# Weight rows of 19,712 bytes in place of 28,672 bytes, in DRAM and in the loads

## The chip, the cores and the metric

The kernel runs on all 8 cores of one Trainium2 chip, the same program on each, with other frames on each core and the same weights on all. Every core has its own copy of the weights in DRAM, and no core talks to another. The metric is the device time of the slowest core, in microseconds; three runs of the kernel before gave a median of 731.61 us (731.29 to 732.65).

## The reference

One layer of a streaming encoder on 256 prompt frames and 64 sample frames, all in fp32, with D = 2048. Each core takes 64 frames (three of the eight repeat others). Cut to what is computed:

```python
n1 = rmsnorm(h);  z = n1 @ w_in                     # 2048 x 6656 -> q | k | v | u | g_a | g_b
a = window_attention(q, k, v, ...) @ w_branch_a     # 1024 x 2048
b = (pool_mix(u) @ pool_group_w * scale) @ w_branch_b
h = h + (sigmoid(g_a) * a + sigmoid(g_b) * b) @ w_out
h = h + square(relu(rmsnorm(h) @ w_up)) @ w_down    # 2048 x 8192, 8192 x 2048
h = h + sigmoid(rmsnorm(h) @ w_ple_gate) * rmsnorm(p @ w_ple_proj)
y = rmsnorm(h)
```

With 64 frames to a core each weight is used once. All weights together are 242.2 MB, and each core reads them all.

## The kernel before

**One stream of weights.** All weight matrices are cut into blocks of 128 rows by 128 to 512 columns and laid one behind the other in the order of their use (`ORDER`: P, Q, KV, GA, U, GB, B, WA and WB, OUT, UP, DOWN, GATE). The stream is 128 partitions high and `COLUMNS` = 473,088 fp32 columns long: 462 slots of 1024 columns. In DRAM it lies in units of `UNIT` columns: all 128 rows of a unit lie one behind the other, so a unit is one contiguous piece (`weights[u * P:(u + 1) * P, ...]`). `UNIT` is 7 slots, 7168 columns, and a row of a unit is 28,672 bytes.

**Loads.** SyncE (SP) alone issues the weight loads (L318), in the order of the list `LOADS`, into the ring `raw` of 28 slots (`RING`). In the middle of the kernel a load is one whole unit, 3.67 MB, with rows of 28 KB. In the first 21 slots, and from 56 to 14 slots before the end, a unit is cut into a load of 3 slots and one of 4 (rows of 12 and 16 KB). The last 14 slots go in loads of 3, 2, 2, 2 and five times 1 slot. Load n waits until TensorE has used the slots whose place in the ring it takes: `used` counts slots, and `freed(n)` is the count that it needs. Each load has a semaphore of its own among 32, `raw_in`.

**Compute.** TensorE walks through the slots (`products`), with the 64 frames as the stationary side and the weights as the moving one. Ahead of each block it waits for the load in which the block's last column lies. Two blocks are taken at once in most stages, on the two halves of the array. Behind certain slots stand side jobs (`JOBS_AFTER`): ScalarE evacuates a panel, TensorE turns it, VectorE and ScalarE finish it. After the last slot comes the last gate panel, the final norm, and two stores of y.

Lines spoken of below: L318 is the weight load; L382 the wait of TensorE for a load; L396 the products of the stages P, Q and GATE; L401 those of KV and U; L416 and L417 the pairs of products of the other stages.

Of the kernel before, what the change touches and what calls it, by code (L numbers as in the profile page):

```python
# [32 lines left out]
PER_PAIR = KA // NPAIR  # L33
QUAD = 4 * T
PANEL = 512
UNIT = 7 * 1024
SLOT = 1024

GATE_PANELS = ((0, 512), (512, 512), (1024, 512), (1536, 256), (1792, 128), (1920, 128))
# [5 lines left out]
RING = 28 * SLOT  # L45
# [24 lines left out]
_at = 0  # L70
# [6 lines left out]
SLOTS = len(BLOCKS)  # L77
COLUMNS = SLOTS * SLOT
UNITS = COLUMNS // UNIT
assert _at == UNITS * UNIT  # L80

SMALL_FIRST = 21
TAIL = {-14: 3, -11: 2, -9: 2, -7: 2}
LOADS = []
while not LOADS or LOADS[-1][1] < COLUMNS:
    _begin = LOADS[-1][1] if LOADS else 0
    _at = _begin // SLOT
    if _at < SMALL_FIRST or SLOTS - 56 <= _at < SLOTS - 14:  # L90
        _n = 4 if _at % 7 else 3
    elif _at < SLOTS - 56:
        _n = 7
    else:
        _n = TAIL.get(_at - SLOTS, 1)
    LOADS.append((_begin, _begin + _n * SLOT))


WINDOWS = ()
LOAD_SEMS = 32  # L100


def load_with(column):

    return sum(begin <= column for begin, _ in LOADS) - 1


def gate_of(n):

    begin, end = LOADS[n]  # L110
    window = [w for left, w in WINDOWS if COLUMNS - begin <= left * SLOT]
# [3 lines left out]
def freed(n):  # L115

    return -(-(LOADS[n][1] - RING) // SLOT)

assert all(LOADS[n - LOAD_SEMS][1] <= freed(n) * SLOT for n in range(LOAD_SEMS, len(LOADS)))
assert all(begin // RING == (end - 1) // RING for begin, end in LOADS)
# [6 lines left out]
def halved(panel):  # L129

    return panel[0] in ("P", "Q", "B", "GATE") and columns(panel) > P
# [73 lines left out]
def encoder_step(nc, x, p_in, gains_in, consts, cache, hist, weights, y, kv_out, pool_out):  # L205
    ctx = ExitStack()
    with ctx:  # L207
# [3 lines left out]
        def sem(name):  # L211
            return ctx.enter_context(nc.semaphore(name))
# [39 lines left out]

        raw_in = [sem(f"raw_in{i}") for i in range(LOAD_SEMS)]
        x_in = [sem(f"x_in{i}") for i in range(2)]
# [40 lines left out]
        def landing(n):  # L295

            return raw_in[n % LOAD_SEMS], 16 * (n // LOAD_SEMS + 1)

        def bank(job):
            return side[JOB[job] % SIDES]  # L300
# [8 lines left out]
        def _(sp):  # L309
            def load(n):  # L310
                begin, end = LOADS[n]
                u, at = divmod(begin, UNIT)
                if freed(n) > 0:
                    sp.wait_ge(used, freed(n))
                gate = gate_of(n)
                if gate is not None:
                    sp.wait_ge(*landing(gate))
                nc.sync.dma_start(raw[:, begin % RING:begin % RING + end - begin],  # L318
                                  weights[u * P:(u + 1) * P, at:at + end - begin]).then_inc(raw_in[n % LOAD_SEMS], 16)

# [10 lines left out]
        def _(pe):  # L331
            seen = {}

            def need(s, v):
                if seen.get(id(s), 0) < v:
                    pe.wait_ge(s, v)
                    seen[id(s)] = v

            def stationary(stage, j, k):

                if stage == "P":
                    need(p_loaded, 16)
                    return p_raw[:, k * T:(k + 1) * T]
                if stage in WIDE:
                    need(x_ready[0], 1)
                    need(x_ready[1], 1)
                    return x_st[:, k * P:(k + 1) * P]
                if stage in ("Q", "GA", "GB"):
                    need(x_ready[0], 1)
                    return x_st[:, k * P + T:(k + 1) * P]  # L350
                if stage == "B":
                    need(*taken(("D", k // 4)))
                    st = d_st
                elif stage == "WA":
                    need(*taken(("O", 0)))
                    st = a_st
                elif stage == "WB":
                    need(*taken(("B", k // 4)))
                    st = b_st
                elif stage == "OUT":  # L360
                    need(mixed, k // 4 + 1)
                    st = st_b
                elif stage == "UP":
                    need(h_gain, k // 4 + 1)
                    st = st_a
                elif stage == "DOWN":
                    need(hid_ready, k // 4 + 1)
                    st = hid
                else:
                    need(h_gain, k // 4 + 5)  # L370
                    st = st_b
                return st[:, k * T:(k + 1) * T]

            def products(slot):
                blocks, i, at = BLOCKS[slot], 0, slot * SLOT
                while i < len(blocks):
                    stage, j, k, col, cols = blocks[i]
                    n, depth = ACC[stage, j], DEPTH[stage]
                    if (k == 0 or stage == "B") and n >= ACCS:
                        pe.wait_ge(evacuated, n - ACCS + 1)  # L380
                    taken_at_once = 4 if stage == "B" else 1 if stage in WIDE or halved((stage, j)) else 2
                    need(*landing(load_with(at + taken_at_once * cols - 1)))  # L382
                    w = raw[:, at % RING:at % RING + cols]
                    if stage == "B":

                        for c in range(2):
                            for rows, g in ((slice(0, T), 0), (slice(T, P), 1)):
                                from_ = at % RING + (2 * g + c) * cols
                                mm = nc.tensor.matmul(acc[n % ACCS][rows, 0:cols], stationary(stage, j, k + 2 * g + c),
                                                      raw[:, from_:from_ + cols], start=c == 0, stop=c == 1)  # L390
                        i, at = i + 4, at + 4 * cols
                        continue
                    if halved((stage, j)):

                        for rows, half in ((slice(0, T), 0), (slice(T, P), cols // 2)):
                            mm = nc.tensor.matmul(acc[n % ACCS][rows, 0:cols // 2], stationary(stage, j, k), w[:, half:half + cols // 2],  # L396
                                                  start=k == 0, stop=k == depth - 1)
                        i, at = i + 1, at + cols
                        continue
                    if stage in WIDE:  # L400
                        mm = nc.tensor.matmul(acc[n % ACCS][:, :], stationary(stage, j, k), w, start=k == 0, stop=k == depth - 1)  # L401
                        i, at = i + 1, at + cols
                        continue
                    if (stage, j) == LAST_GATE and k >= KD - TURNED:
                        if k == KD - TURNED:
                            pe.wait_ge(side_taken[JOB[LAST_GATE] % SIDES], JOB[LAST_GATE] // SIDES)
                            pe.wait_ge(turned, 1)
                        mm = nc.tensor.matmul(bank(LAST_GATE)[:, 0:T], w, st_a[:, k * T:(k + 1) * T], start=k == KD - TURNED,  # L408
                                              stop=False)
                        i, at = i + 1, at + cols  # L410
                        continue

                    tiled = depth - TURNED if (stage, j) == LAST_GATE else depth
                    first, last = k % depth == 0, k % depth == tiled - 2
                    w2 = raw[:, at % RING + cols:at % RING + 2 * cols]
                    nc.tensor.matmul(acc[n % ACCS][0:T, col:col + cols], stationary(stage, j, k), w, start=first, stop=last)  # L416
                    mm = nc.tensor.matmul(acc[n % ACCS][T:P, col:col + cols], stationary(stage, j, k + 1), w2,  # L417
                                          start=first, stop=last)
                    if (stage, j) == LAST_GATE and last:
                        mm.then_inc(tiled_done, 1)  # L420
                    i, at = i + 2, at + 2 * cols
                mm.then_inc(used, 1)
# [78 lines left out]
            for slot in range(SLOTS):  # L501
                products(slot)
                for job in JOBS_AFTER.get(slot, ()):
                    side_job(job)
# [377 lines left out]
```

## Time and profile before

| | |
|---|---|
| median of three runs | 731.61 us |
| profiled execution, from the first to the last instruction on the slowest core | 729.7 us |
| the eight cores | 727.3 to 729.7 us |
| TensorE busy | 560.1 us, 77% |
| VectorE, ScalarE busy | 64.6 and 68.1 us, 9% each |
| moved by DMA on that core | 245.07 MB, mean 336 GB/s |
| share of the chain that ended last: DMA | 76% |

The profile has the span of one execution and no time of its own beside it, so what lies around the span is read from the runs: 731.61 less 729.7 is 1.9 us. A megabyte here is a million bytes. In a timeline by slices, each digit is the busy share of an engine in tenths; 16 DMA engines serve each core. A packet is one row of a load or one write of a semaphore. A clock of 1.00 is TensorE at its full 2.4 GHz.

### The profile page before, as it was taken

The numbers are of one execution on the slowest core, as the hardware profiler recorded it, in microseconds if no ns is written. First come the engines' busy times: TensorE is split into PE (matmuls) and PEld (weight loads), VectorE is DVE, ScalarE is ACT, GpSimd is POOL, SyncE is SP. The second block draws the span as 40 slices with busy tenths as digits, with TensorE's granted clock in tenths as the row PEclk, the third lists the DMA queues.
The fourth block names the chain that finished last, engine by engine and source line by source line (L and its number), as shares of the span: only waits on it lengthen the run. The fifth ranks groups of instructions, "written<-read, shape, count | busy, mean of one in ns | idle before, by whom it ended". The sixth has DMA issues, their size and how long they took to land.

```text
span 729.7 us, 5748 instructions; the slowest of 8 cores (727.3 to 729.7 us)
## 1 busy us (share of the span) xinstructions
PE 560.1 (77%) x2561; PEld 220.6 (30%) x2561; DVE 64.6 (9%) x154; ACT 68.1 (9%) x136; POOL 9.4 (1%) x14
## 2 busy tenths in 40 slices
PE   1879899887878787887878767795686687766875
PEld 0434344333323232322222222231121122222544
DVE  1602100000001011100000000000000000000214
ACT  0402210001100010101100101000000000000102
POOL 0100000000000000000000000000000000000001
PEclk9999999978999899789988999988997898999898
DMA  8999999999999999999999999999999999999993
GB/s 246 338 351 339 336 349 349 346 336 348 347 342 345 347 345 336 348 349 340 347 349 333 347 336 347 347 340 345 351 337 344 344 339 344 335 350 344 350 339 128
DMA packets 13129, 245.07 MB, mean 336 GB/s; under 512 B 1616, under 2 KB 1744, under 8 KB 3248
## 3 DMA queue, kind: packets, MB, share of 16 engines
q1 hardware_dynamic: 12384, 243.08, 96.8%
q10 hardware_dynamic: 720, 1.63, 0.9%
q8 instruction: 20, 0.33, 0.2%
q14 instruction: 5, 0.04, 0.0%
HBM read 243.85 MB, written 0.85 MB: 335 GB/s over the span
## 4 chain that ended last, share of the span: by engine, by line
DMA 76%; PE 22%; SPq 1%; issue 1%; DVE 0%; ACT 0%; DVEq 0%
DMA raw<-in_weights 76%; PE acc L416 16%; PE acc L401 3%; PE side L497 1%; SPq L318 1%; PE acc L396 0%; PE acc L417 0%; PE side L457 0%; PE side L481 0%; DVE sig L778 0%; ACT z L554 0%; DVEq L207 0%; PE side L408 0%; DVE inv L632 0%; PE side L447 0%
## 5 line engine op out<-in xcount | busy, mean ns | idle before, releaser
L416 PE MATMUL acc<-raw,hid 128*64 128x512 f32 x256 | 130.1, 661 | 54.4 <-DMA raw<-in_weights 54.4
L416 PE MATMUL acc<-raw,st_a 128*64 128x512 f32 x256 | 133.8, 670 | 44.6 <-DMA raw<-in_weights 44.5
L417 PE MATMUL acc<-raw,st_a 128*64 128x512 f32 x256 | 133.9, 671 | 0.0
L417 PE MATMUL acc<-raw,hid 128*64 128x512 f32 x256 | 130.0, 661 | 0.0
L416 PEld LDWEIGHTS acc<-raw,hid 128*64 128x64 f32 x256 | 36.7, 152 | 142.6 <-DMA raw<-in_weights 71.2
L416 PE MATMUL acc<-raw,x_st 128*64 128x512 f32 x128 | 65.6, 656 | 12.1 <-DMA raw<-in_weights 12.1
L416 PEld LDWEIGHTS acc<-raw,st_a 128*64 128x64 f32 x256 | 35.8, 151 | 125.2 <-issue 77.8
L417 PE MATMUL acc<-raw,x_st 128*64 128x512 f32 x128 | 65.7, 657 | 0.0
L497 PEld LDWEIGHTS side<-pair,z 128*128 128x128 f32 x324 | 43.7, 208 | 36.5 <-issue 36.5
L497 PE MATMUL side<-pair,z 128*128 128x64 f32 x324 | 48.8, 298 | 0.4
L416 PE MATMUL acc<-raw,st_b 128*64 128x512 f32 (+1 forms) x94 | 38.0, 550 | 11.7 <-DMA raw<-in_weights 11.6
L401 PE MATMUL acc<-raw,x_st 128*128 128x512 f32 x96 | 44.2, 608 | 0.3 <-DMA raw<-in_weights 0.3
L554 ACT ACTIVATE z<-acc,fac 128x512 f32<-128x512 f32 (+2 forms) x32 | 19.9, 623 | 227.7 <-PE acc L417 201.6
L417 PE MATMUL acc<-raw,st_b 128*64 128x512 f32 (+1 forms) x94 | 38.0, 550 | 0.0
L554 ACT ACTIVATE z<-acc 128x512 f32<-128x512 f32 (+1 forms) x22 | 11.9, 539 | 275.0 <-PE acc L417 260.0
L417 PEld LDWEIGHTS acc<-raw,hid 128*64 128x64 f32 x256 | 36.7, 152 | 0.0
L417 PEld LDWEIGHTS acc<-raw,st_a 128*64 128x64 f32 x256 | 35.9, 151 | 0.0
L396 PE MATMUL acc<-raw,st_b 128*64 128x256 f32 (+1 forms) x256 | 30.2, 395 | 7.3 <-DMA raw<-in_weights 4.2
L416 PEld LDWEIGHTS acc<-raw,x_st 128*64 128x64 f32 x128 | 17.2, 147 | 48.1 <-issue 35.8
L401 PEld LDWEIGHTS acc<-raw,x_st 128*128 128x128 f32 x96 | 17.8, 194 | 23.6 <-issue 21.3
L396 PEld LDWEIGHTS acc<-raw,st_b 128*64 128x64 f32 x256 | 18.5, 151 | 18.1 <-issue 7.6
L721 DVE TENSOR_TENSOR hid<-act_of 128x256 f32<-128x256 f32 x16 | 6.8, 425 | 184.3 <-ACT act_of L598 184.3
(116 smaller groups left out, 304.7 us busy)
## 6 DMA issues: line engine op xcount, KB each, us to landing
raw<-in_weights SPq DMA_DIRECT2D x55, 3584.0 KB, 34.8
raw<-in_weights SPq DMA_DIRECT2D x9, 2048.0 KB, 34.4
raw<-in_weights SPq DMA_DIRECT2D x10, 1536.0 KB, 31.8
raw<-in_weights SPq DMA_DIRECT2D x3, 1024.0 KB, 38.5
raw<-in_weights SPq DMA_DIRECT2D x5, 512.0 KB, 34.6
xt<-in_x ACTq DMA_DIRECT2D x2, 512.0 KB, 11.5
out_y<-sig SPq DMA_DIRECT2D x2, 256.0 KB, 2.2
con<-in_consts SPq DMA_DIRECT2D x1, 256.0 KB, 8.0
```

Of the source, the lines that this page charges most:

```text
L318: nc.sync.dma_start(raw[:, begin % RING:begin % RING + end - begin], weights[u * P:(u + 1) * P, at:at + end - begin]).then_inc(raw_in[n % ...
L396: mm = nc.tensor.matmul(acc[n % ACCS][rows, 0:cols // 2], stationary(stage, j, k), w[:, half:half + cols // 2], start=k == 0, stop=k == de ...
L401: mm = nc.tensor.matmul(acc[n % ACCS][:, :], stationary(stage, j, k), w, start=k == 0, stop=k == depth - 1)
L416: nc.tensor.matmul(acc[n % ACCS][0:T, col:col + cols], stationary(stage, j, k), w, start=first, stop=last)
L417: mm = nc.tensor.matmul(acc[n % ACCS][T:P, col:col + cols], stationary(stage, j, k + 1), w2, start=first, stop=last)
L497: mm = nc.tensor.matmul(out[:, c * T:(c + 1) * T], z_of(n)[:, c * P:(c + 1) * P], pair[:, :], start=job != LAST_GATE, stop=True)
L554: nc.scalar.activation(z_of(n)[:, 0:cols], acc[n % ACCS][:, 0:cols], ACT.Copy, scale=scale).then_inc(evacuated, 1)
L721: nc.vector.tensor_tensor(quad(hid, j), of, of, ALU.mult).then_inc(hid_ready, 1)
```

## The change

The same stream of columns lies in DRAM in units of 77 * 64 = 4928 columns. A row of a unit is 19,712 bytes, 77 times 256 bytes; 4928 divides the stream (96 units). Ring, slots, order of the work and number of semaphores stay. The loads are cut anew by `cuts()`: at every unit; at half a unit in the first 21 slots and in the stretch from 56 to 14 slots before the end; at each turn of the ring, since a load must not run over its end; and in the last 14 slots at the same slots as before. There are 133 loads in place of 82: 66 of 4928 columns, 27 of 2464, and 40 pieces between 192 and 4480 columns. Since a slot or a pair of blocks can now lie in two loads or more, TensorE waits for each load from the one that holds the first column to the one that holds the last.

```diff
-UNIT = 7 * 1024
+UNIT = 77 * 64
...
-SMALL_FIRST = 21
-TAIL = {-14: 3, -11: 2, -9: 2, -7: 2}
-LOADS = []
-while not LOADS or LOADS[-1][1] < COLUMNS:
-    _begin = LOADS[-1][1] if LOADS else 0
-    _at = _begin // SLOT
-    if _at < SMALL_FIRST or SLOTS - 56 <= _at < SLOTS - 14:
-        _n = 4 if _at % 7 else 3
-    elif _at < SLOTS - 56:
-        _n = 7
-    else:
-        _n = TAIL.get(_at - SLOTS, 1)
-    LOADS.append((_begin, _begin + _n * SLOT))
+FRONT = 21 * SLOT
+BACK, LAST = COLUMNS - 56 * SLOT, COLUMNS - 14 * SLOT
+TAIL = (0, 3, 5, 7, 9, 10, 11, 12, 13, 14)
+
+
+def cuts():
+
+    whole = range(0, COLUMNS, UNIT)
+    halves = [at + UNIT // 2 for at in whole if at < FRONT or BACK <= at + UNIT // 2 < LAST]
+    turns = range(0, COLUMNS, RING)
+    return sorted({*whole, *halves, *turns, *(LAST + n * SLOT for n in TAIL)})
...
+CUTS = cuts()
+LOADS = list(zip(CUTS, CUTS[1:]))
...
-                    need(*landing(load_with(at + taken_at_once * cols - 1)))
+                    for n_in in range(load_with(at), load_with(at + taken_at_once * cols - 1) + 1):
+                        need(*landing(n_in))
```

On SyncE, at the start of the program, the kernel before issues p, the constants, and seven weight loads that wait for nothing; the later ones wait for `used`:

```order
L322 DMA con<-in_consts 128x512
L318 DMA raw<-in_weights 128x3072
L318 DMA raw<-in_weights 128x4096
L318 DMA raw<-in_weights 128x3072
L318 DMA raw<-in_weights 128x4096
L318 DMA raw<-in_weights 128x3072
L318 DMA raw<-in_weights 128x4096
L318 DMA raw<-in_weights 128x7168
L318 DMA raw<-in_weights 128x7168 [waits used] x54
```

The changed kernel, at the same place:

```order
L322 DMA con<-in_consts 128x512
L318 DMA raw<-in_weights 128x2464 x10
L318 DMA raw<-in_weights 128x4032
L318 DMA raw<-in_weights 128x896 [waits used]
L318 DMA raw<-in_weights 128x4928 [waits used] x5
L318 DMA raw<-in_weights 128x3136 [waits used]
L318 DMA raw<-in_weights 128x1792 [waits used]
L318 DMA raw<-in_weights 128x4928 [waits used] x5
```

The first turn of the ring is filled by 11 loads in place of 7, and each later turn by 7 in place of 4, two of them pieces at the turn's end and start.

On TensorE, in the stage UP, the first products of a panel; a load of the kernel before serves seven pairs between two waits (`raw_in` is the semaphore of a load, `evacuated` that of the accumulator's reader):

```order
L416 MATMUL acc<-raw,st_a 64x512 [waits raw_in29,evacuated]
L417 MATMUL acc<-raw,st_a 64x512
L497 MATMUL side<-pair,z 128x64 [waits evacuated,side_taken1]
L497 MATMUL side<-pair,z 128x64 x3
L416 MATMUL acc<-raw,st_a 64x512
L417 MATMUL acc<-raw,st_a 64x512
L416 MATMUL acc<-raw,st_a 64x512
```

In the changed kernel, whose lines for these are one higher, the same place, and the next wait four or five pairs on:

```order
L417 MATMUL acc<-raw,st_a 64x512 [waits raw_in17,evacuated]
L418 MATMUL acc<-raw,st_a 64x512
L498 MATMUL side<-pair,z 128x64 [waits evacuated,side_taken1]
L498 MATMUL side<-pair,z 128x64 x3
L417 MATMUL acc<-raw,st_a 64x512
L418 MATMUL acc<-raw,st_a 64x512
L417 MATMUL acc<-raw,st_a 64x512
L418 MATMUL acc<-raw,st_a 64x512
L417 MATMUL acc<-raw,st_a 64x512
L418 MATMUL acc<-raw,st_a 64x512
L417 MATMUL acc<-raw,st_a 64x512
L418 MATMUL acc<-raw,st_a 64x512
L417 MATMUL acc<-raw,st_a 64x512 [waits raw_in18]
```

No product is moved, added or left out; only the waits stand at other products, and there are more of them.

## Rows read from the trace of the kernel before

**Rows 1.** Spans and granted clock: two of the eight cores, and both dies.
```profile
core 0: 729.7 us, clock 0.907
core 1: 727.3 us, clock 0.889
...
die 0 (median of its cores): 728.3 us, clock 0.895
die 1 (median of its cores): 728.8 us, clock 0.892
```
**Rows 2.** The page's 40 slices of 18.2 us: DMA busy, rate.
```profile
DMA  8999999999999999999999999999999999999993
GB/s 246 338 351 339 336 349 349 346 336 348 347 342 345 347 345 336 348 349 340 347 349 333 347 336 347 347 340 345 351 337 344 344 339 344 335 350 344 350 339 128
```
**Rows 3.** The page's chain that ended last, by engine.
```profile
DMA 76%; PE 22%; SPq 1%; issue 1%; DVE 0%; ACT 0%; DVEq 0%
```
**Rows 4.** Who waited for whom: us in total, times, longest.
```profile
PE acc L416 <- DMA raw<-in_weights: 131.2, 52, 5.0
...
PE acc L396 <- DMA raw<-in_weights: 26.9, 7, 15.3
```
**Rows 5.** Waits of SyncE's queue: us in total, times, longest.
```profile
SPq L318 <- PE acc L417: 561.1, 65, 14.9
SPq L318 <- PE acc L396: 64.5, 7, 19.0
SPq L318 <- PE acc L401: 36.7, 3, 16.5
```
**Rows 6.** The weight load's line: ns min/median/max of an issue, us to landing.
```profile
L318 SPq DMA_DIRECT2D raw<-in_weights x82: 327/328/5169, 1.6 to 693.6; - x82
...
DMA to landing us min/median/max: 13.6/34.7/47.0
```
**Rows 7.** Stretches of core 0: us, busy (count), clock, DMA share, GB/s last.
```profile
0.00:8.00 8.00, 0.00 (x0) 0.00 (x0) 0.17 (x1) 1.28 (x1) 1.15 (x5) 1.00 0.62 103
8.00:40.00 32.00, 21.86 (x123) 11.34 (x124) 13.61 (x25) 7.78 (x14) 4.58 (x3) 1.00 1.01 346
...
710.00:720.00 10.00, 8.35 (x122) 6.94 (x123) 3.50 (x10) 1.87 (x5) 1.35 (x2) 1.00 0.65 230
720.00:729.70 9.70, 3.19 (x30) 2.39 (x26) 4.54 (x15) 2.56 (x6) 0.66 (x2) 0.70 0.16 57
```
**Rows 8.** The middle and the stretch behind it, core 0, then core 1.
```profile
80.00:640.00 560.00, 442.64 (x1830) 161.35 (x1830) 26.98 (x65) 43.67 (x79) 0.00 (x0) 0.90 1.00 344
640.00:700.00 60.00, 42.25 (x236) 18.27 (x234) 5.34 (x14) 3.41 (x6) 0.85 (x1) 0.94 0.99 346
...
80.00:640.00 560.00, 449.41 (x1822) 161.96 (x1822) 26.98 (x65) 41.72 (x77) 0.00 (x0) 0.88 1.00 344
640.00:700.00 60.00, 44.60 (x246) 18.86 (x244) 5.34 (x14) 3.41 (x6) 0.85 (x1) 0.90 1.00 345
```
**Rows 9.** Queue q1 in 80 to 640, 640 to 700, 700 to 712 us: packets, MB, share.
```profile
q1 hardware_dynamic: 7655, 192.03, 99.7%
...
q1 hardware_dynamic: 1656, 20.73, 99.2%
...
q1 hardware_dynamic: 698, 4.10, 98.8%
```
**Rows 10.** The same answer's total line for 700 to 712 us.
```profile
DMA packets 699, 4.12 MB, mean 343 GB/s; under 512 B 77, under 2 KB 77, under 8 KB 335
```
**Rows 11.** Queue q1 over the whole span, from the page.
```profile
q1 hardware_dynamic: 12384, 243.08, 96.8%
```

## The prediction

> **What bounds the kernel now.** I read the cores first: the two dies differ by 0.5 us at the same clock [rows 1], so the profile is of an undisturbed run and every core tells the same. The chain of waits comes next: three quarters of it are weight loads, the rest products that run while a load is in flight [rows 3]. The waits agree. TensorE waits 131.2 us in front of L416 and 26.9 us in front of L396 for weights, 158 us together [rows 4]. SyncE in its turn waits for TensorE in front of its loads, 561.1, 64.5 and 36.7 us [rows 5]. That looks like a circle, but it only says that the ring is full: a load is asked for as soon as its place is free, and lands 34.7 us later at the median [rows 6], in the middle over three loads' worth of time (a load of 3.67 MB at 344 GB/s takes 10.7 us). So the DMA queues always hold work. The slices show that: DMA is at 9 tenths or more from the second slice to the last but one [rows 2], and in the middle the share is 1.00 [rows 8]. The kernel is a stream of 242.2 MB with a start of 8 us, in which 103 GB/s flow [rows 7], and an end in which the rate falls to 230 and then 57 GB/s [rows 7]. Between 8 and 712 us, 704 us, the stream flows at 343 to 346 GB/s [rows 7, 8, 10]. Its time is bytes over rate. A change to how the bytes lie is worth what it does to the rate; nothing else in it can move the end by more than a microsecond or two.
>
> **The change part by part.** The sum is made against the span of 729.7 us; the median of the runs is 1.9 us above it, and a difference in the span is taken over to 731.61 as it stands.
>
> Bytes: the same 242.2 MB. No term.
>
> SyncE issues 51 more loads. One takes 0.328 us at the median [rows 6], 16.7 us in all, spread over 700 us, against waits of 662 us [rows 5] that hide them. The issue can take as long as 5.169 us [rows 6], but with some 30 us of loads in flight even ten of that size would not empty a queue. At the start 11 loads fill the ring in place of 7: four more issues, 1.3 us, while the first landing takes 13.6 us [rows 6]. Cost zero; without the cover of the full ring it would be 16.7 us at most.
>
> TensorE waits at more places. Nothing is queued behind the new waits but its own products, and those who wait for the products are the evacuations and SyncE's next load. A load of 4928 columns is used 4.8 slots at a time in place of 7, so on the whole products start a little sooner after the landing and free the ring sooner. With 158 us of waits for weights to absorb it [rows 4], the gain or loss is zero on the path. The last nine steps of a few slots end where they did, three of them cut once more; what follows the last landing, some 10 us [rows 7], stays. A cut more could cost or save a few tenths; I take zero.
>
> Packets: a load is 128 rows and 16 writes of its semaphore, 144 packets, so 51 loads bring 7344 more to the 12,384 of the queue [rows 11]. Whether that costs anything can be read off, because the kernel before already has short rows at both ends. From 640 to 700 us the loads have rows of 12 and 16 KB, 14.3 KB on average. The queue moved 20.73 MB in 1656 packets there, 80 to the megabyte, against 192.03 MB in 7655 packets, 40 to the megabyte, in the middle [rows 9]. If a packet cost time that binds, the rate would be lower there. It is higher: 346 and 345 GB/s on the two cores shown against 344, and likewise on the other six (345 or 346 there, 344 in the middle) [rows 8]. The first 32 us of the stream, with short rows too, run at 346 [rows 7]. The mean of 345.5 is 0.44% above 344. The changed kernel has 133 times 144 = 19,152 packets for 242.2 MB, 79 to the megabyte, as many as that stretch.
>
> How much of the 0.44% to take? If packets to the megabyte were the measure, all of it, over the 600 us from 40 to 640 us: -2.6 us. If the bytes of a row are the measure, a step from 28.7 to 19.7 KB is 0.45 of the step to 14.3 KB, counted in rows to the megabyte (50.7 less 34.9, over 69.8 less 34.9): 0.20% of 600 us, -1.2 us. If the stretches differ for another reason, such as the stage, nothing. I take -1.2, the middle one. For the ends, where rows go from 14.3 to 9.9 KB, I take nothing: from 700 to 712 us, with rows of 8 KB and less, the rate is 343 [rows 10] and shows no further gain.
>
> Starts of rows: nothing in the trace before has a row that begins off a multiple of 4 KB, so this term is bounded from both sides by the nearest rows, the slices between the second and the last but one [rows 2]. The best, 351 GB/s, held through 600 us in place of 344 gives 600 * (344/351 - 1) = -12.0 us; the worst, 333, gives 600 * (344/333 - 1) = +19.8 us. Both are far. The slices scatter about 344 on every side, and the trace shows all eight cores at the same 344 in the middle, which speaks for a shared limit of the memory and not for a collision of addresses that would strike at random. I take zero.
>
> Sum: 0 + 0 + 0 - 1.2 + 0 = -1.2 us. Span 728.5, median 731.61 - 1.2 = 730.4 us.
>
> A rule that speaks against the change: the Trainium skill, "DMA: Bandwidth & Descriptors", section "How a descriptor splits into AXI transactions", says that a read must begin at a multiple of 256 bytes, and that a row that begins elsewhere fetches the bytes ahead of it for nothing. A row of 19,712 bytes is 77 such pieces and loses nothing, but the second half of a unit begins 9856 bytes in, 38 pieces and a half. By the page that is 4 more beats of 32 bytes to 308, 1.3%, on the 14 loads of 2464 columns that begin there, 17.7 MB. As an estimate from that page, 0.23 MB or 0.7 us would be added, and the median would be 731.1. No run here shows it so far.
>
> **The rivals.** First, spread addresses (faster). Rows of 28,672 bytes are 7 times 4096, so every row begins at the same place within a block of 4 KB, and whatever rows the 16 engines read at once, they begin alike. Rows of 19,712 bytes are 77 times 256, and begin at 16 different places of a block. If the memory now loses time because engines meet at one place in it, the rate rises. For it: slices of 349 to 351 exist [rows 2], so the stream can go faster than its mean. Against it: a load lasts 10.7 us and nothing keeps the engines in step. Price: halfway to the best slice, 347.5 GB/s, 600 * (344/347.5 - 1) = -6.0 us, 725.6 us. The Trainium skill, "HBM Reference", section "Access", puts a core's share at about 358 GB/s when both cores of a pair stream; at that rate the estimate for the 600 us would be -23 us. No row here shows a slice above 351.
>
> Second, a price on every packet (slower). The engines' share is 99.7% in the middle [rows 9], so a fixed cost of a packet adds if the engines are the limit and not the memory. For it: from 700 to 712 us, at 170 packets to the megabyte (698 over 4.10 MB [rows 9]), the rate is 343 in place of 346. That is 0.9% of 12 us, 0.1 us on 16 engines, over 370 packets more than at 80 to the megabyte: 4.5 ns each. For 7344 packets on 16 engines: 459 * 4.5 ns = 2.1 us, 733.7 us. Against it: doubling the packets from 40 to 80 cost nothing [rows 8, 9]. It decides as soon as a packet costs more than the 1.2 us of the forecast over 459, 2.6 ns.
>
> Third, cut blocks (slower). A row that begins and ends within a 4 KB block reads that block in two parts at both ends, at two times or from two engines, and the memory loses what it gained by whole blocks. For it: 28 KB rows read only whole blocks, and nothing in the trace shows what parts cost. Against it: the rows of a unit lie one behind the other, so the other part of a block is always read by the same load, within its 10 us. Price: a little under halfway to the worst slice, 340 GB/s, 600 * (344/340 - 1) = +7.1 us, 738.7 us.
>
> Fourth, that nothing at all happens: the short-row gain is not the rows' doing, 731.6 us. I count it with the forecast, as no run could part it by 1.2 us.
>
> **How the numbers follow.** A run of this kernel can tell about 0.2%, 1.5 us, from no change; faster begins below 730.15 and slower above 733.07. Forecast with the fourth case 0.45, range 728.5 to 732.5: of this 0.18 faster, 0.26 same, 0.01 slower. Spread addresses 0.25, all faster. Price on packets 0.17: 0.03 same, 0.14 slower. Cut blocks 0.13, slower. Sum: faster 0.43, same 0.29, slower 0.28. The range over the cases is 724 to 737.5: it leaves out the lower part of the first rival and most of the third, under 0.2 together.
>
> **What would show it.** The windows of 80 to 640 us: 344.7 GB/s by the forecast, 347.5 by the first rival, under 343.3 by the second, 340 by the third, on all cores alike. The start of 8 us and the end after the last landing should stand as they are; if the stream's rate is the same and the time is not, I am wrong about the ends. DMA share should stay at 1.00; below 0.99 in the middle, SyncE's issues or the ring would be at fault, which I have put at nothing. TensorE's waits for weights should rise or fall with the rate and not by themselves.

## The result and the profile after

The changed kernel takes 738.24 us at the median of four runs (737.79 to 739.54), against 731.75 us of the kernel before on the same chip: a ratio of 1.0082, 95% interval 1.0066 to 1.0099. It is slower by 6.0 us by the ratio, 6.5 by the medians. The forecast was 730.4 us, the range ended at 737.5. In the profiled execution the slowest core took 735.9 us in place of 729.7 [rows 1], and the cores lie further apart, 731.4 to 735.9 us. TensorE's granted clock does not explain it: in this execution it was lower on one die, and the cores of that die end 1.5 us earlier at the median.

```profile
die 0 (median of its cores): 734.8 us, clock 0.891
die 1 (median of its cores): 733.3 us, clock 0.854
```

The page of the changed kernel: DMA busy and rate in 40 slices of 18.4 us, the packets, queue q1, and the chain by engine, to be held against [rows 2, 3, 11].

```profile
DMA  8999999999999999999999999999999999999993
GB/s 240 336 345 339 343 338 347 331 347 335 345 341 345 339 344 344 340 345 347 341 343 344 338 343 346 339 343 345 338 344 339 345 340 340 337 338 339 338 340 110
DMA packets 20473, 245.08 MB, mean 333 GB/s; under 512 B 2432, under 2 KB 3072, under 8 KB 6112
...
q1 hardware_dynamic: 19728, 243.08, 96.8%
...
DMA 79%; PE 19%; DVE 0%; issue 0%; SPq 0%; DVEq 0%; ACT 0%
```

The same bytes flow in 7344 more packets, and the last seven full slices, where before 335 to 350 stood, now read 337 to 340. The queues are as full as they were: the DMA digits stay at 9.

Stretches of core 0 of the changed kernel (columns as in [rows 7]: the last three are clock, DMA share and GB/s):

```profile
8.00:40.00 32.00, 20.72 (x120) 10.26 (x121) 13.74 (x25) 8.00 (x14) 4.24 (x2) 1.00 1.00 345
80.00:640.00 560.00, 450.48 (x1833) 163.68 (x1833) 27.02 (x65) 43.00 (x78) 0.00 (x0) 0.87 1.00 343
640.00:700.00 60.00, 41.82 (x238) 16.06 (x234) 5.33 (x14) 3.42 (x6) 0.85 (x1) 0.97 1.00 340
710.00:720.00 10.00, 9.29 (x123) 7.13 (x121) 2.11 (x5) 1.34 (x4) 0.85 (x1) 0.99 0.77 272
```

Queue q1 in two stretches of core 1, 80 to 640 us and 640 to 700 us (packets, MB, share of 16 engines), against [rows 9]:

```profile
q1 hardware_dynamic: 12833, 191.55, 99.8%
...
q1 hardware_dynamic: 2546, 20.38, 99.4%
```

So the loss is spread over the stream, and thickest at its two ends. Taken over all eight cores, the megabytes of q1 between 80 and 640 us are 192.20 on average before and 191.29 after, 0.91 less or 2.7 us at 343 GB/s. From 640 to 700 us they are 20.71 and 20.33, 0.38 less or 1.1 us, a fall of 1.8%: precisely in the stretch whose short rows I had read as a sign that short rows are cheap. The first 80 us have 0.31 MB less, 0.9 us; from 8 to 40 us the mean rate of the cores falls from 348 to 342 GB/s. By 700 us 4.7 us are gone: 7.45 MB are left to move on average where 5.84 were. The rest of the 6.2 us by which the slowest core's span grew comes behind 700 us, in short loads, and the cores end 4.5 us apart in place of 2.4. What follows the last landing of weights is as long as before, 9.7 and 9.6 us on the slowest core.

The waits tell that nothing but the stream has changed. SyncE's queue, TensorE's waits for weights, and the line of the load (ns min/median/max of an issue, then us to landing), on core 3:

```profile
SPq L318 <- PE acc L418: 549.7, 102, 11.0
SPq L318 <- PE acc L397: 51.7, 12, 8.4
SPq L318 <- PE acc L402: 26.1, 3, 8.9
```

```profile
PE acc L417 <- DMA raw<-in_weights: 118.2, 61, 5.8
...
PE acc L397 <- DMA raw<-in_weights: 29.0, 14, 14.7
```

```profile
L318 SPq DMA_DIRECT2D raw<-in_weights x133: 327/328/9501, 1.6 to 707.6; - x133
...
DMA to landing us min/median/max: 13.0/34.8/41.5
```

628 us of waits against 662 [rows 5], 0.328 us for an issue, 34.8 us to landing against 34.7 [rows 6]: the ring is full as before. TensorE waits 147 us in place of 158 [rows 4]; its clock was lower on this core (0.882 against 0.907) and it was busy 579.0 us in place of 560.1. One issue of 9.5 us passed without a dent in the DMA digits.

### The profile page after: what moved, and what is told of

Same layout as the page of the kernel before. It is cut to its first block, busy times and chain, and to the rows that moved or that the text cites. A ratio compares the mean times of both kernels' runs of the same rounds, so it can differ in the third digit from the quotient of the medians.

```text
span 735.9 us, 5807 instructions; the slowest of 8 cores (731.4 to 735.9 us)
## 1 busy us (share of the span) xinstructions
PE 579.0 (79%) x2561; PEld 222.2 (30%) x2561; DVE 64.8 (9%) x154; ACT 68.3 (9%) x136; POOL 9.4 (1%) x14
## 4 chain that ended last, share of the span: by engine, by line
DMA 79%; PE 19%; DVE 0%; issue 0%; SPq 0%; DVEq 0%; ACT 0%
DMA raw<-in_weights 79%; PE acc L417 13%; PE acc L402 2%; PE side L498 2%; PE acc L397 1%; PE acc L418 0%; PE side L494 0%; PE side L467 0%; SPq L318 0%; PE side L458 0%; PE side L473 0%; PE side L482 0%; DVE sig L779 0%; DVEq L207 0%; PE side L409 0%
## 5 line engine op out<-in xcount | busy, mean ns | idle before, releaser
L417 PE MATMUL acc<-raw,hid 128*64 128x512 f32 x256 | 137.0, 685 | 54.8 <-DMA raw<-in_weights 54.8
L417 PE MATMUL acc<-raw,st_a 128*64 128x512 f32 x256 | 146.2, 724 | 30.4 <-DMA raw<-in_weights 30.4
L418 PE MATMUL acc<-raw,st_a 128*64 128x512 f32 x256 | 146.3, 725 | 0.0
L418 PE MATMUL acc<-raw,hid 128*64 128x512 f32 x256 | 137.0, 685 | 0.0
L417 PEld LDWEIGHTS acc<-raw,st_a 128*64 128x64 f32 x256 | 38.1, 160 | 119.9 <-issue 80.4
L498 PEld LDWEIGHTS side<-pair,z 128*128 128x128 f32 x324 | 45.5, 216 | 37.0 <-issue 37.0
L498 PE MATMUL side<-pair,z 128*128 128x64 f32 x324 | 51.1, 307 | 0.1
L418 PEld LDWEIGHTS acc<-raw,st_a 128*64 128x64 f32 x256 | 38.1, 160 | 0.0
L397 PE MATMUL acc<-raw,st_b 128*64 128x256 f32 (+1 forms) x256 | 27.5, 358 | 11.7 <-DMA raw<-in_weights 11.7
L417 PE MATMUL acc<-raw,b_st 128*64 128x512 f32 x32 | 20.4, 769 | 3.8 <-DMA raw<-in_weights 3.8
## 6 DMA issues: line engine op xcount, KB each, us to landing
raw<-in_weights SPq DMA_DIRECT2D x66, 2464.0 KB, 34.7
```

The source lines that it names most:

```text
L498: mm = nc.tensor.matmul(out[:, c * T:(c + 1) * T], z_of(n)[:, c * P:(c + 1) * P], pair[:, :], start=job != LAST_GATE, stop=True)
```

## The experiments

The kernel before is timed beside every set of runs. It takes 730 to 743 us from one set to another, mostly on other chips, but once 736.4 and once 730.2 us on what is listed as the same chip. So each run is read by its ratio to the kernel before in its own set, and ratios of different sets are compared with more caution. One percent is 7.3 us. Every kernel here computes the whole step.

### Do the starts of rows cost, or the packets?

The changed kernel, with rows at a pitch of 5120 columns:

```diff
+PITCH = 5 * 1024
...
-    weights = stream.reshape(P, UNITS, UNIT).transpose(1, 0, 2).reshape(UNITS * P, UNIT)
+    weights = np.zeros((UNITS * P, PITCH), np.float32)
+    weights[:, :UNIT] = stream.reshape(P, UNITS, UNIT).transpose(1, 0, 2).reshape(UNITS * P, UNIT)
```

> The changed kernel, its 133 loads and 4928-column rows as they are, but each row lies in DRAM at a pitch of 5120 columns (20,480 bytes), so that rows begin at multiples of 4 KB again (the 192 columns behind a row are never read). Theory S (where rows start costs the rate): back to about the time before, 731.7 us, middle at 344 GB/s. Rival P (a price on every packet or load: 51 loads, 7344 packets more): stays at 738.2 us, since it has the same packets.

Measured: 1.0171 (1.0146 to 1.0195). Neither theory had this. With every whole row back on a multiple of 4 KB the kernel is slower still, by nearly a percent, with the same packets. So something costs time that is neither in the packets nor healed by 4 KB starts: the place of the rows. As the run adds gaps too, it does not settle alone what the starts are worth; the run with 256 bytes in front, below, does.

The kernel before, with `PITCH = UNIT + 64` in the same way:

> The kernel before with its 82 loads and 28 KB rows, but rows at a pitch of 28,928 bytes, 28 KB and 256 bytes more, so that rows begin off multiples of 4 KB. Theory S: about 736 to 739 us, the middle below 343 GB/s. Rival P: 731.7 us as before.

Measured: 1.0030 (1.0015 to 1.0044). Between the two: a small loss. But this run changes two things, the start of the rows and the gap of 256 bytes between them.

The kernel before, with each unit of the middle in two loads:

```diff
-        _n = 7
+        _n = 4 if _at % 7 else 3
```

> The kernel before with every unit of the middle cut into a load of 3 and one of 4 slots, as at its ends: 137 loads of 12 and 16 KB rows, all beginning at multiples of 4 KB, in place of 82. Theory S: 731.7 us, or up to 2.6 us less if short rows are faster. Rival P: 55 loads more at the price seen (6.5 us for 51 loads): 738.7 us.

Measured: 1.0017 (1.0003 to 1.0031), 1.3 us for 55 more loads. Far less than the 7 us of a theory that puts all on the loads, and more than nothing.

The changed kernel with its halves cut at a multiple of 256 bytes:

```diff
-    halves = [at + UNIT // 2 for at in whole if at < FRONT or BACK <= at + UNIT // 2 < LAST]
+    halves = [at + 38 * 64 for at in whole if at < FRONT or BACK <= at + 38 * 64 < LAST]
```

> The changed kernel with units cut at column 2432 in place of 2464, so that also the 14 second halves begin at multiples of 256 bytes. If the 128 bytes by which they miss one cost the end its rate (340 GB/s in 640 to 700 us against 346 before), that stretch comes back to 343 or more and 1 us is saved, 737.2 us. If not, 738.2 us.

Measured: 1.0091 (1.0060 to 1.0121), the same as the changed kernel within the intervals. The 0.7 us that the prediction drew from the Trainium skill ("DMA: Bandwidth & Descriptors", section "How a descriptor splits into AXI transactions") for halves that begin 128 bytes off is not to be seen; an effect that small could hide in the interval.

### Does the distance between rows cost, or their odd length?

The changed kernel with `PITCH = 7 * 1024`, its loads as they are:

> The changed kernel, its 133 loads as they are, with rows at a pitch of 28,672 bytes, as in the kernel before (the 2240 columns behind each row are never read). Theory L (the distance between rows in DRAM decides): ratio to before 1.002, as for the halved loads at that pitch. Rival R (rows that are no multiple of 4 KB long, and their small pieces, are what costs, wherever they begin): 1.008 or more. Theory P alone stays at 1.002.

Measured: 1.0116 (1.0093 to 1.0139). Theory L and theory P both had 1.002 and fall; rival R holds so far.

The kernel before with `PITCH = 8 * 1024`, and with `PITCH = 9 * 1024`:

> The kernel before, 82 loads, 28 KB rows at a pitch of 32 KB, a power of two; 4 KB behind each row are never read. Theory L: clearly slower than before, ratio 1.01 or more, as 16 engines then read at the same place of a large power of two. Rival R: 1.000.

Measured: 1.0054 (1.0038 to 1.0070). Theory L asked for 1.01 or more and rival R for 1.000; neither has it.

> The kernel before, 28 KB rows at a pitch of 36 KB, an odd multiple of 4 KB; 8 KB behind each row are never read. Theory L with only powers of two bad: 1.000. A theory by which gaps between rows cost (a unit is no longer one contiguous piece): 1.005 or more here and in the run with 32 KB. Rival R: 1.000.

Measured: 1.0037 (1.0022 to 1.0053). At 32 and at 36 KB the kernel is slower alike, within the intervals, so a power of two is not what matters here. The theory of gaps asked for 1.005 or more in both; at 36 KB that is just inside the interval. Rows with a gap behind them are slower in all five cases, by 0.3 to 0.5% on the kernel before and by 0.3 and 0.9% on top of the changed kernel. A gap also moves the next row further off, and no run here parts the two.

The changed kernel with units of 6 slots:

```diff
-UNIT = 77 * 64
+UNIT = 6 * 1024
```

> The changed kernel's code with units of 6 slots (6144 columns, rows of 24,576 bytes): contiguous units, rows that begin and end at multiples of 4 KB, loads of 6 slots in the middle, cut at the turns of the ring, and of 3 slots at the ends. Theory R: 1.001. Theory L: between 1.000 and 1.015, by how the pitch of 24 KB falls.

Measured: 1.0084 (1.0061 to 1.0107). With this one rival R falls: no row is odd, none begins or ends off 4 KB, there are no gaps and only 107 loads, and it loses as much as the change. Its stretches on core 2 (344, 346 and 343 GB/s in the kernel before [rows 8, 10]):

```profile
80.00:640.00 560.00, 470.12 (x1814) 171.26 (x1814) 26.58 (x66) 44.87 (x87) 0.00 (x0) 0.82 1.00 340
640.00:700.00 60.00, 45.37 (x216) 16.45 (x212) 5.12 (x14) 3.34 (x7) 0.00 (x0) 0.90 0.99 330
700.00:712.00 12.00, 7.70 (x65) 4.53 (x66) 1.87 (x4) 1.09 (x2) 0.85 (x1) 1.00 1.00 320
```

The rate falls most, to 330 and 320, where the loads take only part of a unit's row.

### Units of other sizes

The kernel before once more, for its trace:

> The kernel before, once more, for a trace on the same chip as the other three. Ratio 1.000; its middle (slots 42 to 406) gives the time per slot against which theirs stands.

Measured: 0.9995 (0.9981 to 1.0008). Over its eight cores q1 moved 192.96 MB between 80 and 640 us; in the first set it was 192.20. Two sets of the same kernel thus differ by 0.76 MB, nearly as much as the change takes away, so megabytes are compared within one set only.

The kernel before with units cut into 5 and 2 slots (`_n = 2 if _at % 7 else 5`):

> The kernel before with each unit of the middle cut into a load of 5 slots and one of 2 (rows of 20 and 8 KB at the pitch of 28 KB), 137 loads. Theory T (the uneven small pieces that the turn of the ring cuts are what costs): 1.004 or more. Theory U (units that are smaller, so that 128 rows together are a shorter piece of DRAM, are what costs): 1.002, as for the cut into 3 and 4.

Measured: 1.0038 (1.0022 to 1.0055), 2.8 us for 55 more loads. Its interval overlaps that of the cut into 3 and 4, so the two may be one price of about 0.3%, and theory T isn't shown. By 700 us 0.94 MB less have moved than in the trace of the kernel before in this set, 2.7 us; but 0.21 of them are lost behind 640 us, where the edit changes nothing, so single traces differ by that much.

The kernel before with `UNIT = 14 * 1024`, loads unchanged:

> The kernel before with units of 14 slots: the same 82 loads of the same rows, but rows at a pitch of 57,344 bytes, two loads (or four) to a unit of 7.3 MB. Theory U, if bigger units are better still: 0.996 to 0.999. Theory U, if what counts is that a load is one contiguous piece: 1.003 or more. Theory T: 1.000.

Measured: 1.0131 (1.0107 to 1.0154). Here loads, packets, row lengths and starts within 4 KB are those of the kernel before, and only the place of the rows in DRAM differs: two rows read one after the other are 56 KB apart in place of 28, and half of each is left for the next load. That alone costs 9.6 us. By 700 us 2.27 MB less have moved than in the trace of the kernel before in this set, 6.6 us; the rest is lost behind. Core 1 (the last three again clock, DMA share and rate). From 712 to 720 us it still streams at 308 GB/s, where the cores of the kernel before, in the first set, had only 128 to 197 left:

```profile
80.00:640.00 560.00, 444.50 (x1809) 161.51 (x1806) 25.95 (x62) 43.27 (x78) 0.00 (x0) 0.88 1.00 341
...
712.00:720.00 8.00, 6.35 (x56) 3.50 (x52) 2.10 (x5) 0.86 (x2) 0.85 (x1) 1.00 0.88 308
```

Units of 3.5 slots, each load one whole unit:

```diff
-UNIT = 77 * 64
+UNIT = 7 * 512
...
-    halves = [at + UNIT // 2 for at in whole if at < FRONT or BACK <= at + UNIT // 2 < LAST]
...
-    return sorted({*whole, *halves, *turns, *(LAST + n * SLOT for n in TAIL)})
+    return sorted({*whole, *turns, *(LAST + n * SLOT for n in TAIL)})
```

> Units of 3.5 slots: rows of 14,336 bytes, each load one contiguous unit of 1.84 MB, eight to a turn of the ring and so no cuts at the turns, 139 loads, only the last 14 slots in smaller ones. Theory U: 1.008 or more, the units being smaller still than 19.7 KB times 128. Theory T: 1.002. If every load's start in the unit counts (a load that is a whole unit is best): under 1.002.

Measured: 1.0057 (1.0039 to 1.0075), 4.2 us for 57 more loads, each of them contiguous but those of the last 14 slots. It is less than theory U asked for: smaller units are not worse in step with their size.

### The price of a packet

The changed kernel once more:

> The changed kernel once more, for a trace on the same chip as the other three. Ratio 1.008.

Measured: 1.0076 (1.0053 to 1.0100), on another chip.

The kernel before, with the middle loaded slot by slot:

```diff
-        _n = 7
+        _n = 1
```

> The kernel before, each unit of the middle loaded slot by slot: 412 loads in place of 82, rows of 4 KB at the pitch of 28 KB. Theory P, linear in loads at the 2 to 3 us seen for 55 more: 330 more loads cost 12 to 18 us, ratio 1.016 to 1.025. Rival (no price on a load, only on the place of rows): under 1.005.

Measured: 1.0305 (1.0280 to 1.0330), 22.5 us for 330 more loads. This is above the 12 to 18 us of theory P; its rival, no price at all, falls by far more. Core 3, 80 to 640 us, and q1 in that stretch:

```profile
80.00:640.00 560.00, 429.83 (x1759) 124.45 (x1757) 25.34 (x61) 40.33 (x74) 0.00 (x0) 0.98 1.00 328
...
q1 hardware_dynamic: 50416, 183.59, 99.4%
```

50,416 packets in place of 7655, and 328 GB/s in place of 344, with the DMA share still at 1.00 and TensorE at a higher clock than before. 330 loads are 47,520 packets, 2970 for each of 16 engines: 22.5 us over 2970 is 7.6 ns for a packet. The run changes one thing more: each load reads a seventh of every row and leaves the rest for later. So 7.6 ns may hold some cost of place. The records of single packets in the trace of the kernel before speak for the packets. The commonest duration of a row is 159 ns for 4096 bytes, 309 for 8192, 460 for 12,288, 611 for 16,384 and 1062 for 28,672: 150.5 ns for each 4 KB and 8.5 ns on top. A write of a semaphore, 4 bytes, takes 9 ns.

With 8.5 ns taken off every packet, what is left can be held against the bytes. These are means over the packets of all eight cores, summed from their records, in ns for each 4096 bytes:

| | all | packets' 8.5 ns | the rest |
|---|---|---|---|
| before, 80 to 640 us | 190.4 | 1.4 | 189.0 |
| after, 80 to 640 us | 191.4 | 2.3 | 189.1 |
| before, 640 to 700 us | 188.7 | 2.8 | 185.9 |
| after, 640 to 700 us | 192.7 | 4.3 | 188.4 |
| slot by slot, 80 to 640 us (another set) | 198.9 | 9.6 | 189.3 |

In the middle of the changed kernel the packets' fixed time accounts for the whole loss, 0.5% of 560 us or 2.8 us, as far as such a sum can tell: it takes for granted that none of the 8.5 ns is made up for elsewhere. From 640 to 700 us it accounts for 0.5 of 1.1 us, and something else comes on top.

Units of 14 KB rows, two to a load in the middle:

```diff
...
+                to = raw[:, begin % RING:begin % RING + end - begin]
+                if end - begin == UNIT:
+                    two = weights[2 * u * P:2 * (u + 1) * P, :].rearrange("(b p) c -> p b c", p=P)
+                    nc.sync.dma_start(to.rearrange("p (b c) -> p b c", b=2), two).then_inc(raw_in[n % LOAD_SEMS], 16)
...
```

> Units of 14,336-byte rows, as in the run that was at 1.0057, but in the middle one load takes two units, 128x2 rows: 84 loads, the rows as many and as long as there. If a load has the price (its issue and its 16 semaphore writes): the middle as before, ratio 1.002 from the ends. If a row has the price or the layout: 1.005 to 1.006.

Measured: 1.0099 (1.0075 to 1.0123). With as many rows as the run at 1.0057 and 55 loads fewer it should have been no slower; it is slower by 0.4%. The two runs come from different sets. So fewer loads buy nothing here, and what is left to cost is the order of the addresses: by the access pattern (`p b c`), each row is now followed by one from another unit, 1.8 MB away. This is the second run, beside that with 56 KB, in which the order of places in DRAM is what got worse.

The changed kernel without halves in the back (`if at < FRONT`):

> The changed kernel without the cut at half a unit between 56 and 14 slots before the end: 124 loads. That stretch took 65.1 us against 63.6 before. If the halves cost (more loads, or half rows read and half left for later): 63.8 us there, and 1 to 1.5 us less in all than the changed kernel, ratio 1.0065. If the pitch costs: 65 us and 1.008.

Measured: 1.0079 (1.0056 to 1.0103), no different from the changed kernel beside it (1.0076). The nine halves there are not where the loss sits. What they cost is under what this run can tell; in the traces q1 moves 0.18 MB more from 640 to 700 us without them, 0.5 us.

### The start of rows by itself

The kernel before, with the weights behind 256 bytes in DRAM:

```diff
+        weights = weights[64:64 + UNITS * P * UNIT].rearrange("(r c) -> r c", c=UNIT)
...
+    weights = np.concatenate([np.zeros(64, np.float32), weights.reshape(-1)])
```

> The kernel before, with 256 bytes in front of the weights in DRAM: the same 82 loads, 28 KB rows at a pitch of 28 KB without gaps, but every row, and every cut of a row, begins 256 bytes behind a multiple of 4 KB. If the start of rows is what the changed kernel still loses by: 2 to 3 us slower, ratio 1.003 to 1.004. If not: 1.000, and the rest of its loss lies in the distance of rows and the length of contiguous pieces.

Measured: 1.0009 (0.9997 to 1.0022). The interval takes in no change and goes up to 1.6 us. Every row is moved 256 bytes against the kernel before, and begins and ends inside a block of 4 KB if the rows before began at one. That by itself is not what costs 6 us, and gains nothing either. All rows still begin alike here; starts that are spread over a block, as in the changed kernel, are only in runs that change more.

Rows of 56 KB, loaded whole:

```diff
-UNIT = 7 * 1024
+UNIT = 14 * 1024
...
-        _n = 7
+        _n = 7 if _at % 14 else 14
```

> Units of 14 slots, in the middle loaded whole: 55 loads in place of 82, rows of 56 KB, contiguous, 3888 packets fewer. By the packets' price of 7.6 ns: 243 * 7.6 ns = 1.8 us less, ratio 0.9975. Against it: half the ring is one load, so SyncE asks for the next one only when TensorE is through with 14 slots; if TensorE at its lower clock isn't through in 21 us, the queues run dry, DMA share under 0.99 and a ratio above 1.00. The ends, cut at the pitch of 56 KB, may cost what they did in the run with the same units and loads of 7 slots (3.7 us in the last 14 slots).

Measured: 1.0337 (1.0310 to 1.0364). The try at a version that beats both fails, in the way named against it. Core 7, DMA busy and rate in slices of 18.9 us, and the middle:

```profile
DMA  8999949879999989999999989999999999999994
GB/s 255 335 362 341 344 172 334 291 256 334 338 340 310 321 304 328 341 340 341 341 346 343 347 325 338 343 341 340 341 340 341 343 343 350 324 354 346 337 336 164
...
80.00:640.00 560.00, 438.32 (x1768) 163.18 (x1768) 29.18 (x70) 44.88 (x87) 0.00 (x0) 0.83 0.96 327
```

In the sixth slice the queues run half empty (4 tenths, 172 GB/s) and the share of the middle is 0.96: with half the ring in one load, SyncE asks too late. From 94 to 114 us TensorE is busy without a break (20.00 of 20 us), the DMA share is 0.56, and SyncE's longest wait for TensorE there is 38.7 us. This is what a stall by the ring looks like, and the changed kernel has none of it.

## Why the prediction was wrong

**What bounds the kernel** held. The stream of weights sets the time, the time behind its last landing stayed, and the loss shows as rate, at a DMA share of 1.00. SyncE's 51 issues cost nothing that shows, and neither do TensorE's waits: they fell while the rate fell, where the prediction had them move together.

**The step on packets failed**, and with it the forecast. I read that packets are free from one stretch: 345.5 GB/s between 640 and 700 us with 80 packets to the megabyte, against 344 in the middle with 40 [rows 8, 9]. That stretch differs in more than its rows, and a difference of 0.44% in it was taken for a law, with the sign that pleased. The table above shows what it hid: the packets' time doubles there, from 1.4 to 2.8 ns for each 4 KB, and the rest falls by more, from 189.0 to 185.9; why, stays open. The run with 330 more loads gives 7.6 ns for a packet. By it the changed kernel's 7344 packets, 459 for an engine, cost 3.5 us, where the sum has -1.2. At smaller steps the price is less sure: 55 more loads cost 1.3 and 2.8 us, and 57 in other units 4.2, where 7.6 ns would give 3.8; so the 51 loads may cost 1.2 to 3.8 us. In the trace of the cut into 5 and 2 slots the packets' 8.5 ns add 1.3 ns for each 4 KB and the rest falls by 1.1 (against the kernel before in its set, 80 to 640 us), so a packet's time can be made up for in part. The second rival had the mechanism and the sign, at 4.5 ns, 2.1 us and 733.7 us, and its mark, a middle under 343.3 GB/s, is what came: 342 or 343 on every core. It got a chance of 0.17, because I held the stretch of 640 to 700 us against it.

**The step on the starts of rows held**: taken at zero, and 0.7 us (none to 1.6) in the run that has it alone. The third rival (cut blocks, +7.1 us) falls with it. The first (spread addresses, faster) falls with the result, and with the pitch of 28 KB and 256 bytes, which spreads the starts over a block and is 0.3% slower. The 358 GB/s that the prediction sets beside it are in the Trainium skill, "HBM Reference", under "Specifications (TRN2)"; the middle of no run here reached more than 345. That the third's 738.7 us lies nearest to the result is chance: rows of 24 KB that cut no block are as slow.

**A step was missing**, the distance between rows and the order in which places in DRAM are read. The sum has bytes, issues, waits, packets and starts. It has no term for a unit being 2.5 MB in place of 3.7, though the diff says it. The same loads of the same rows at 56 KB distance cost 1.3%, and units of 24 KB, 0.8%, of which the 25 loads more would be 1.7 us by the packets' price and 4.5 us are left. For the changed kernel some 2.5 us of 6 are left beyond the packets at 7.6 ns, up to 5 by the lowest price above. By the table they lie near the two ends of the stream and not in its middle. That the place of rows costs is shown; that it accounts for what is left here is not shown, it is only what remains when the rest is taken off. Why 28 KB is better than 14, 19, 24, 32, 36 and 56 KB isn't settled. That gaps, or the greater distance that comes with them, cost fits five runs, that far jumps cost fits two, but the cut into 3 and 4 slots leaves half of every row for later and costs almost nothing.

**The range** ended at 737.5, 0.7 us short. It was cut from the cases as if one of them at a time could come true; a price on packets and a loss that is probably of the layout came together.

## What to carry to other kernels

A DMA engine's share of 1.00 does not say whether bytes or packets fill it: in a kernel that streams weights without a pause, count the packets and take a few nanoseconds for each on each engine, here 3 to 8, before calling a finer cut free. A rate that differs by half a percent between two stretches of one kernel is no measurement of one thing in which they differ; a kernel that changes that thing by a large factor is a far better one, and costs one run. Change pitch and unit of a layout as one would change a tile size, by trying, since alignment to 4 KB predicted none of the results here.

## What was not expected of the hardware

Eight cores that draw 344 GB/s each from memory still lose time to a fixed cost of a packet: 328 GB/s with loads in rows of 4 KB, 344 with 28 KB, at a full queue in both and on different chips, with 8.5 ns on top of the bytes in the commonest record of a row. Rows of 28 KB with 4 KB of unread memory behind each are 0.5% slower than without, and with 256 bytes 0.3%. And reading two contiguous units in turn, row by row, costs 0.4% against reading them one after the other, although the rows and the bytes are the same (two runs of different sets, whose intervals just touch).
